# The first weight piece of the next stage, taken in by the stage in front at nine joints

### What is the reference?

```python
def hawk_dilated_layer(x, ...):                 # layer 1
    h = rms_norm(x, norm_g) @ w_in              # (512,1024) @ (1024, HAWK_IN)
    ym = memory_attention(qm, rms_norm(mem, mem_norm_g), w_mem_kv)
    yb = dilated_attention(q, k, v)
    y = concat([ya * silu(za), yb * silu(zb), ym * silu(zm)])     # width 1792
    return x + y @ w_out

def nsa_layer(x, ...):                          # layer 2
    o = g0 * compressed + g1 * selected + g2 * window             # attention
    y = concat([o * silu(z), ym * silu(zm)])                      # width 1280
    return x + y @ w_out

def second_block(x, ...):                       # layers 3 and 4
    for l in range(2):
        q, k, v, cb, cc, cu, qm, gates = split(x @ w_in[l])
        y_attn = diff_attention(rope(q), rope(k), v, lam)
        y_conv = short_gated_conv(cb, cc, cu, conv_w[l])
        y_mem = memory_attention_2(qm, mem, w_mem_kv[l])
        g = sigmoid(gates)
        merged = g[0] * (y_attn @ w_br_attn[l]) + g[1] * (y_conv @ w_br_conv[l]) + g[2] * (y_mem @ w_br_mem[l])
        x = layer_norm(ALPHA * x + merged @ w_out[l])
        x = layer_norm(ALPHA * x + grouped_moe(x))
```

### What does the change do?

The nine joints are: memory attention to the q projection (three times), dilated attention to the output product, selected attention to the output product, differential attention to the merge of the branches (twice), merge to the output product (twice). At each of them the stage in front now loads the first weight piece into a room of its own (tiles that are free by then), rounds and splits it on ScalarE and VectorE at a fixed unit of its loop (`head.at`; before the last merge step in the merge), and TensorE runs the first row of products (k = 0) as its last work in that stage. For the output products the first rows of the activations are rounded and split there as well. The second piece, which still goes to slot 1, is started once the last product of the stage in front is done. The new stage begins with row k = 1, without idle products. Among the expert weights that the second block fetches ahead, one room of eight moves from the first fetch to the last one.

```diff
+def load_head(sp, s, head):
+    for i, (dst, src) in enumerate(head.loads):
+        sp.dma_start(dst, src).then_inc(s.head_loaded[i], 16)
+
+def round_head(act, s, head):
+    for k in range(head.ks):
+        act.wait_ge(s.head_loaded[k // 2], 16)
+        act.activation(as_r(head.hi[:, k, :]), head.lo[:, k, :], ACT.Copy).then_inc(s.head_rounded, 1)
+    for raw, hi in head.y:
+        act.activation(as_r(hi), raw, ACT.Copy).then_inc(s.head_rounded, 1)
+
+def split_head(dve, s, head):
+    for k in range(head.ks):
+        dve.wait_ge(s.head_rounded, k + 1)
+        dve.tensor_tensor(as_r(head.lo[:, k, :]), head.lo[:, k, :], as_r(head.hi[:, k, :]).bitcast(F32), ALU.subtract).then_inc(s.head_split, 1)
+    for i, (raw, hi) in enumerate(head.y):
+        dve.wait_ge(s.head_rounded, head.ks + i + 1)
+        dve.tensor_tensor(as_r(raw), raw, as_r(hi).bitcast(F32), ALU.subtract).then_inc(s.head_split, 1)
+
+def begin_head(pe, s, head):
+    pe.wait_ge(s.head_split, head.ks + len(head.y))
+    head.product(pe, 0)
...
 def projection(...):
-            idle_products(pe, m, 4 if ahead or early else 11)
+            if not head:
+                idle_products(pe, m, 4)
...
                         for k in (2 * pair, 2 * pair + 1):
-                            pe.wait_ge(s.first_split, k + 1)
+                            if head and k == 0:
+                                continue
+                            if not head:
+                                pe.wait_ge(s.first_split, k + 1)
...
 def output_product(...):
-            idle_products(pe, m, 4)
...
                 if q == 0:
-                    for k in range(ks):
-                        pe.wait_ge(s.y_split, k + 1)
-                        pe.wait_ge(s.first_split, k + 1)
+                    w_hi, w_lo = head.hi, head.lo
+                    for k in range(1, ks):
...
 def column_attention(...):
+            if head.free is not None:
+                sp.wait_ge(s.scores_ready, cnt.pieces[head.free + 1])
+            load_head(sp, s, head)
+            sp.wait_ge(s.multiplied, cnt.products[n_units])
+            start_second(sp, m, head)
...
-            if early:
-                for place in (1, 2):
-                    wait_left(sp, max(k for k in range(n_units) if k % n_buf == place))
-                start_first(sp, m, early)
...                                                          # TensorE, last in the stage
+            begin_head(pe, s, head)
...                                                          # VectorE, in its loop over the units
+                if k == head.at:
+                    split_head(dve, s, head)
...                                                          # ScalarE, in its loop over the units
+                if k == head.at:
+                    if head.y:
+                        act.wait_ge(s.out_taken, sum(j <= k - lag - 2 for j in outs))
+                    round_head(act, s, head)
...
 def merge_branches(...):
+            load_head(sp, s, next_head)
+            sp.wait_ge(s.read, 4 * len(pieces))
+            start_second(sp, m, next_head)
...
+            pe.wait_ge(s.gated, 4 * len(steps))
+            begin_head(pe, s, next_head)
...
+            act.wait_ge(s.added, 8)
+            round_head(act, s, next_head)
...
+            split_head(dve, s, next_head)
             merge(len(steps) - 1)
...                                                          # where the heads are made
+            head = head_start(m, w, HAWK_COLS["q"], hi, lo, 4, column_products(m, hi, lo, xT), (4, 4), at=1)
+            head = head_start(m, a["hawk_w_out"][0], 0, hi, lo, first[1], token_products(m, hi, lo, yT, y_hi), second,
+                              y=[(yT[k], y_hi[k]) for k in range(first[1])], free=3 * DIL_GROUPS - 1, at=3 * DIL_GROUPS + 1)
+            head = head_start(m, a["nsa_w_out"][0], 0, hi, lo, first[1], token_products(m, hi, lo, y, y_hi), second,
+                              y=[(y[k], y_hi[k]) for k in range(first[1])], free=3 * 9 + 4, at=4 * 9 + 4 - 4)
+            head = head_start(m, w, IN2["q"], cc, cb, 4, column_products(m, cc, cb, xT), (4, 4), at=1)
+            head = head_start(m, w, IN2["gates"] + D, hi, lo, 4, column_products(m, hi, lo, xT), (4, 4), free=7, at=2 * DA_HEADS)
```

More of the change, by code:

```diff
@@ L180, in rows_of, with head_start @@
     return w[k0 * P:(k0 + ks) * P, col:col + n].rearrange("(k p) n -> p k n", p=P)
[L183 to L190, removed]
+HEAD_SIGNALS = ("head_loaded*2", "head_rounded", "head_split")
+def head_start(m, w, col, hi, lo, ks, product, second, y=(), free=None, at=None):
+    return bag(hi=hi, lo=lo, ks=ks, product=product, y=y, free=free, at=at,
+               loads=[(lo[:, k:min(k + 2, ks), :], rows_of(w, k, min(2, ks - k), col, 512)) for k in (0, 2)],
+               second=[(weight_part(m, 1)[1][:, k:min(k + 2, second[1]), :], rows_of(w, second[0] + k, min(2, second[1] - k), col, 512))
+                       for k in (0, 2)])
@@ L191, in start_first, with start_second, take_second @@
+def begin_head(pe, s, head):
+    pe.wait_ge(s.head_split, head.ks + len(head.y))
+    head.product(pe, 0)
+def start_second(sp, m, head):
+    for i, (dst, src) in enumerate(head.second):
         sp.dma_start(dst, src).then_inc(m.early[i], 16)
     m.n_early += 1
-def take_first(sp, m, loaded):
+def take_second(sp, m, loaded):
     for i in range(2):
         sp.wait_ge(m.early[i], 16 * m.n_early)
-        sp.sem_inc(loaded[i], 16)
+        if loaded[i] is not None:
+            sp.sem_inc(loaded[i], 16)
@@ new lines, in column_products, with product, token_products @@
+def column_products(m, hi, lo, x):
+    def product(pe, k):
+        for j in range(4):
+            mm = three_passes(pe, m.ps[:, j * BANK:(j + 1) * BANK], (hi[:, k, j * P:(j + 1) * P], lo[:, k, j * P:(j + 1) * P]),
+                              (x.hi[:, k, :], x.lo[:, k, :]), k == 0, False)
+        return mm
+    return product
+def token_products(m, hi, lo, y, y_hi):
+    def product(pe, k):
+        for t in range(TT):
+            toks = slice(t * P, (t + 1) * P)
+            mm = three_passes(pe, m.ps[:, t * BANK:(t + 1) * BANK], (y_hi[k][:, toks], y[k][:, toks]), (hi[:, k, :], lo[:, k, :]), k == 0, False)
+        return mm
+    return product
@@ L256, in products @@
         job = plan[n].job
-        x, (hi, lo) = job.get("x", xT), weight_part(m, slot)
+        x, (hi, lo) = job.get("x", xT), (head.hi, head.lo) if head and n == 0 and slot == 0 else weight_part(m, slot)
         bank = (4 * (n % 2) + j) * BANK
@@ L294, in _ @@
                         continue
-                    if n == 0 and slot == 0 and early:
+                    if n == 0 and head:
+                        if slot:
+                            take_second(sp, m, s.weights_loaded[2:4])
                         continue
@@ L416, in _ @@
                     mm.then_inc(s.pair_read, 1)
-                for pair in range(2 if narrow(job) else 0):
+                by_pair = narrow(job) or (head and n == 0)
+                for pair in range(2 if by_pair else 0):
                     pe.wait_ge(s.weights_split[1], 2 * wn + pair + 1)
@@ L436, in take_turned @@
                                        scale=job["turn"].scale).then_inc(s.hi_taken, 1)
-            for k in range(4):
+            for k in range(0 if head else 4):
                 act.wait_ge(s.first_loaded[k // 2], 16)
@@ L685, in _ @@
         def _(act):
[L686 to L691, removed]
+            for k in range(head.ks, K):
+                act.activation(as_r(y_hi[k]), yT[k], ACT.Copy).then_inc(s.y_rounded, 1)
             if rider.act:
@@ L742, in _ @@
                 w_hi, w_lo = weight_part(m, q % 2)
[L743 to L748, removed]
+                for k in range(k0, k0 + ks) if n == 0 and q else ():
+                    dve.wait_ge(s.y_rounded, k - head.ks + 1)
+                    dve.tensor_tensor(as_r(yT[k]), yT[k], as_r(y_hi[k]).bitcast(F32), ALU.subtract).then_inc(s.y_split, 1)
                 if q:
@@ L1261, in memory_pairs, with memory_heads_64 @@
     return units
-def memory_heads_64(nc, m, qms, kms, vm, yT, first, early):
+def memory_heads_64(nc, m, qms, kms, vm, yT, first, head):
     column_attention(nc, m, memory_pairs(m, qms, kms, vm, gated_by(yT, first), lambda h: 1024 * (h % 2), 2048), 2, 2, 3, 3, "alone",
-                     early=early, n_keys=3)
+                     head=head, n_keys=3)
 def lru_rider(sb, m, a, xa, yT, steps):
@@ L1425, in hawk_layer @@
                 ], ahead=True, rider=rider)
-            memory_heads_64(nc, m, qms, kms, vm, restT, 4, first_loads(m, w, 4, HAWK_COLS["q"]))
+            hi, lo = (flat(xa[:, :, :])[:, half * 4 * SEQ:(half + 1) * 4 * SEQ].rearrange("p (k n) -> p k n", k=4) for half in range(2))
+            head = head_start(m, w, HAWK_COLS["q"], hi, lo, 4, column_products(m, hi, lo, xT), (4, 4), at=1)
+            memory_heads_64(nc, m, qms, kms, vm, restT, 4, head)
         with Tensors(nc) as sb1:
@@ L1434, in hawk_layer @@
```

(42 more changed lines are left out.)

87 lines of the change are left out of this document (40 added, 47 removed).

### Where does the old version spend its time?

How to read it: one execution, slowest core, us unless ns; L and a number is a source line. 1 busy time by engine, 2 the same in 40 slices (tenths; PEclk the granted TensorE clock), 3 DMA queues, 4 the chain that set the end, 5 groups by cost and what they waited for, 6 DMA issues and landing times. The chain is left out here.

```text
span 3151.4 us, 35626 instructions
## 1 busy us (share of the span) xinstructions
PE 2965.2 (94%) x13732; PEld 2326.6 (74%) x13732; DVE 1905.8 (60%) x2847; ACT 1139.2 (36%) x1973; POOL 347.9 (11%) x476
## 2 busy tenths in 40 slices
PE   7989999899999899999999899999999999989997
PEld 6768867687666777776787688868677678767885
DVE  5653335453586445665545788855575564668887
ACT  3351032221563212162002577731215300257774
POOL 0120021000451002220000300100121000011001
PEclk9999999899999999999999999999999999999999
DMA  3312302233802222202235699833220223569995
GB/s 118 98 54 87 103 26 71 72 101 96 339 1 88 87 80 84 81 10 78 88 94 203 261 398 405 354 104 99 71 81 14 80 82 96 195 242 360 406 401 197
DMA packets 155502, 465.17 MB, mean 148 GB/s; under 512 B 17190, under 2 KB 34760, under 8 KB 129992
## 3 DMA queue, kind: packets, MB, share of 16 engines
q1 hardware_dynamic: 146552, 430.94, 38.2%
q0 software_dynamic: 8784, 31.99, 2.7%
HBM read 413.08 MB, written 49.81 MB: 147 GB/s over the span
## 5 line engine op out<-in xcount | busy, mean ns | idle before, releaser
L167 DVE CAST weights_r<-weights 128x1024 fp32r<-128x1024 f32 (+4 forms) x248 | 205.9, 830 | 648.1 <-DMA weights<-in_w_in 210.5
L154 PE MATMUL ps<-x_cols_hi_r,weights_r 128*128 128x512 f32 x896 | 361.7, 404 | 4.2 <-DVE weights_r L355 2.7
L169 DVE TENSOR_TENSOR weights_r<-weights,weights_r 128x1024 fp32r<-128x1024 f32 (+4 forms) x248 | 359.2, 1448 | 8.5
L155 PE MATMUL ps<-x_cols_lo_r,weights_r 128*128 128x512 f32 x896 | 357.2, 399 | 0.0
L156 PE MATMUL ps<-x_cols_hi_r,weights_r 128*128 128x512 f32 x896 | 357.0, 398 | 0.0
L1132 POOL TENSOR_SCALAR weights<-weights,weight 128x256 f32<-128x256 f32 (+3 forms) x304 | 151.8, 519 | 640.9 <-DVE weight L1023 399.3
L154 PEld LDWEIGHTS ps<-x_cols_hi_r,weights_r 128*128 128x128 f32 x896 | 170.4, 190 | 50.7 <-issue 4.6
L155 PEld LDWEIGHTS ps<-x_cols_lo_r,weights_r 128*128 128x128 f32 x896 | 170.7, 190 | 42.0 <-issue 1.4
L1073 ACT ACTIVATE weights<-weights,minus_top 128x256 f32<-128x256 f32 (+3 forms) x304 | 166.8, 551 | 96.2 <-DVE minus_top L986 96.2
L156 PEld LDWEIGHTS ps<-x_cols_hi_r,weights_r 128*128 128x128 f32 x896 | 170.3, 190 | 41.8
L154 PE MATMUL ps<-hawk_xT_hi_r,weights_r 128*128 128x512 f32 x384 | 154.1, 401 | 6.8 <-DVE weights_r L169 5.5
(11 more groups left out here) (585 smaller groups left out, 6854.2 us busy)
## 6 DMA issues: line engine op xcount, KB each, us to landing
weights<-in_w_in SPq DMA_DIRECT2D x76, 512.0 KB, 4.0
weights<-in_hawk_w_in SPq DMA_DIRECT2D x52, 512.0 KB, 3.9
weights<-in_w_in SPq DMA_DIRECT2D x26, 1024.0 KB, 5.4
x_cols_hi<-in_w_exp_gate SPq DMA_DIRECT2D x22, 1024.0 KB, 7.3
x_cols_lo<-in_w_exp_up SPq DMA_DIRECT2D x18, 1024.0 KB, 8.8
attn_T<-in_w_exp_down SPq DMA_DIRECT2D x18, 1024.0 KB, 8.9
weights<-in_w_exp_down SPq DMA_DIRECT2D x16, 1024.0 KB, 8.2
block_x<-expert_x_rows SPq DMA_DIRECT2D x31, 512.0 KB, 9.0
```

Of the source, the lines that this page charges most:

```text
L154: pe.matmul(out, as_r(left[1]), as_r(right[0]), start=start, stop=False)
L155: pe.matmul(out, as_r(left[0]), as_r(right[1]), start=False, stop=False)
L167: dve.tensor_copy(as_r(hi), lo).then_inc(rounded, 1)
L169: dve.tensor_tensor(as_r(lo), lo, as_r(hi).bitcast(F32), ALU.subtract).then_inc(done, 1)
```

### How long did it take before?

| | |
|---|---|
| median of 3 runs | 3155.29 us (3147.18 to 3156.29) |
| the profiled execution's own time | 3153.02 us |
| its span, granted clock | 3151.4 us, 0.98 |
| TensorE busy | 2965.2 us (94%) |
| VectorE busy | 1905.8 us (60%) |
| ScalarE busy | 1139.2 us (36%) |
| GpSimd busy | 347.9 us (11%) |
| DMA | 465.17 MB, mean 148 GB/s |

### Did it help?

New time over old: 0.9976, so close to no change.

The change runs in 3144.49 us (median of 19, 3135.39 to 3151.09) against 3151.17 us before (median of 19): ratio 0.9976, 95% interval 0.9966 to 0.9987, or about 7.6 us. By its median that is a gain, and one within 0.3%; the medians themselves differ by 6.7 us. The profiled execution of the change took 3140.64 us with a span of 3138.2 us; that of before had a span of 3151.4 us.

What follows compares the result with a forecast made beforehand. TensorE, busy 94% of the span, was taken to bound the kernel, standing still at the joints. Gains of 9 us at two merge joints and 10.6 us at seven attention joints, about 19 us, gave 3136 us, between 3122 and 3153.

Steps and rivals of the forecast that it cites:

- The merge to the output product gains 4.5 us, twice: Two joints from merge to output product: second row 3.7 to 5 us after the products instead of 8.9; gain 9 us.
- Behind an attention TensorE is slow already, so that the row costs 5.1 us there: Seven joints behind attentions: products 0.43 us apart; row 5.1 us plus 0.9 barrier against 8.2 to 9.1, gaining 2.2 to 3.1 each.
- Half of the split is lost in the memory, dilated and selected attentions, little behind the differential one: Seven attentions: VectorE's split, 2.50 us for four rows, half lost except differential; leaves 1 us thrice, 1.5 twice, 2.3 twice.
- the 1.5 us that were to remain at the dilated and the selected joint: Dilated and selected attention to output product: gain left after half the split, with activations' rows, is lost; 1.5 us each.
- The strongest way to the other side: Attentions: splits and piece waits wholly on their chains, 21 us, clock falling at barriers; 3168 us; slower by over 0.3%: 0.08.

### Why was the prediction wrong in size?

The prediction was 3136 us, a gain of about 19 us; measured were 3144.5 us, a gain of about 7.6 us (ratio 0.9976, interval 0.9966 to 0.9987). The direction held, the size did not. That the time still lies between 3122 and 3153 us is in part luck: both what the joints give back and what the attentions lose were set too low, and the two errors work against each other. Besides, the forecast started from 3155.29 us, the median of three runs, where 19 runs give 3151.17 us.

The main cause: the split of the first weight piece (VectorE's subtraction of the rounded part, row by row), moved into the attentions in front, stands in VectorE's ordered stream ahead of work that TensorE waits for. In the trace of the change TensorE was idle for 2.75 us in the fourth layer's memory attention and for 2.79 us in the third layer's differential attention, and the product behind each gap ran at a granted clock of 0.50 for most of its time, in 3.48 and 4.08 us instead of 1.88 and 2.42 us. The stages of the memory attention grew by 6.0 to 6.7 us and those of the differential attention by 6.7 us, of which the new row of products (twelve matmuls of the next stage) explains about 2 us. With only the split one step later in the two differential attentions the first of these stages fell from 79.0 to 74.4 us and the kernel to a ratio of 0.9939 (0.9916 to 0.9961); with only the split spread out in the memory attentions these stages fell from 27.5 to 23.3 us in layers 3 and 4 and the kernel to 0.9952 (0.9934 to 0.9969, which overlaps the interval of the change, so that the stages show it and not the whole). Both still had the head, its loads and its row.

Point by point:

- *The merge to the output product gains 4.5 us, twice.* Right: the second row starts 3.6 us after the merge's products end instead of 9.0 us, 5.4 us less. VectorE's split before the last merge step cost TensorE nothing that the trace shows: its first moved product follows the merge's last one 0.23 us later.
- *Behind an attention TensorE is slow already, so that the row costs 5.1 us there.* Wrong. The products of 0.43 us each were read as half clock, but in the kernel before the window 2227.60 to 2231.30, with the last eight products of the fourth layer's memory attention, has a granted clock of 1.00:

```profile
2227.60:2231.30 3.70, 3.65 (x10) 1.39 (x8) 1.46 (x4) 0.41 (x1) 0.00 (x0) 1.00 0.59 230
```

  They are products of plain f32; the rounded operands of the dense stages go at 0.23 us apart at the same clock. The Trainium skill, in "FP8 and Floating Point Precision", section "TensorE Precision Notes", says that true FP32 takes four passes through the array; the trace agrees in kind, with 0.43 us for each of the two instructions of a product. The row took 2.8 us in front, and the stage behind the barrier lost the 3.4 us at half clock that it had begun with before (an estimated 1.7 us of time, half of them). So the stages behind the joints became 51.9 us shorter; less the row in the seven attentions in front, about 14 us, that is 38 us, where the forecast had 24 to 31 us (9 us, and 2.2 to 3.1 us seven times).
- *Half of the split is lost in the memory, dilated and selected attentions, little behind the differential one.* This is the step that failed: 1.25 us (half of 2.50) at a memory joint and at most 0.8 us (3.1 less 2.3) at a differential one were set down, and 4.2 us (27.5 to 23.3) and 4.6 us (79.0 to 74.4) came back when the split was moved. Over the seven attentions some 24 us were lost, where the forecast took off 5 to 11 us. The split was priced by VectorE's own time for it, 2.50 us. Left out were VectorE's wait for ScalarE's rounding in front of it (1.67 us), the late start of the next scan or mix, and the clock. In the differential attention the scans are done by then, but the mix of the last weights is not, and the split stood ahead of it. With TensorE kept busy by idle products in that gap, the split left in place, the product took 2.42 us again and the stage 77.3 us, in both such stages of one execution: 1.7 us of the 4.6 us are the clock, and 2.9 us are left for the delay. The Trainium skill says in "TensorE: Matmul & The Clock Gate", section "What's actually happening", that the clock follows how busy TensorE has recently been; this run agrees, since the same late product kept its clock. The Trainium skill, in "TensorE: Matmul & The Clock Gate", section "Architectural detail: the array is 16× 32×32, not 1× 128×128", calls the queues of ScalarE and VectorE strict FIFO; the trace agrees: GpSimd had the weights ready at 1413.84, but VectorE's mix of them started at 1416.10, as the split ended. One more slip is small: the 1.5 us that were to remain at the dilated and the selected joint do not come out of the terms, as half of a split twice as long, 2.5 us, leaves at most 0.6 us.
- *The strongest way to the other side: the splits and the waits for their pieces lie wholly on the attentions' chains, and the clock falls at each barrier.* Its first part was the true mechanism: the splits were to cost 21 us, and some 24 us were lost. Its time for the whole kernel, 3168 us, was too high, as the joints gave back more than was forecast. Two of its parts did not come. In none of the attentions did ScalarE wait for a piece to land. And the clock did not fall at the barriers of the nine joints, where TensorE is idle for just 0.9 us; it fell inside the attentions, as behind the gaps of 2.75 and 2.79 us.
- *Not seen:* the output product behind the selected attention became only 1.3 us shorter where the others became 6.9 to 7.0 us shorter. Its early start uncovered two waits of VectorE, for the small loads of the tables (4.0 us) and for a weight piece issued behind them. In the change this stage took 63.0 us. With the piece issued ahead of the small loads it took 65.7 us, with VectorE's product that needs the small loads one step later 61.2 us, and with both 58.6 us. With these and the moves of the split the kernel took 3121.42 us, ratio 0.9899 (0.9861 to 0.9937): about what a change with its work in the right places is worth.

That the dilated and the selected attention lose to the split as well is likely (2.5 and 3.0 us longer, 2 us of it the row), but was not tried by itself; the clock in these stages differs between executions by as much.

### What carries over to other kernels?

Work that is moved off a barrier into the stage in front has to be placed in the order of each engine it uses: look for a stretch in which that engine waits for a later product, and split the work to fit it, rather than counting the engine's idle share. Price a delay of TensorE's inputs with the clock behind the gap, and look at the granted clock of a window before calling a slow pitch half clock. When a stage starts earlier, ask which of its loads and waits were hidden only by the late start.

### What did the runs show of the hardware?

The same stage with the same instructions can spend a long stretch at half clock in one execution and none in another. The differential attention of layer 3, the same in two kernels, is shown first from the kernel with the split moved in the memory and differential attentions and the weight piece issued ahead of the small loads, then from the one with the same moves and VectorE's product that needs the small loads one step later:

```profile
1339.90:1414.30 74.40, 71.51 (x396) 55.05 (x396) 53.73 (x188) 49.30 (x156) 16.83 (x32) 1.00 0.08 24
```
```profile
1343.70:1432.10 88.40, 85.50 (x396) 66.90 (x396) 54.17 (x188) 50.05 (x156) 16.74 (x32) 0.83 0.07 20
```

That is 14 us more for one stage, at a granted clock of 0.83: 30.7 us of it were at half clock, from 1.1 us after its start. Both executions have the same idle time of TensorE, 1.5 us at the barrier in front and no gap of over 0.9 us inside the stage. The ten runs of the second kernel lie between 3118.25 us at a mean granted clock of 0.984 and 3156.84 us at 0.972. A gap does not always cost the clock either: in the first layer's memory attention with the split spread out, TensorE is idle for 2.4 us before the transposes in each execution; in one the clock stayed full and the stage took 22.2 us, in another it fell for 3.4 us and the stage took 23.5 us. And in all four kernels with the split one step later in the differential attentions the differential attention of layer 4 had 3.4 to 6.8 us at half clock near its start, and took 75.9 to 77.5 us; in the four others it had none there. What sets the one or the other was not tried; it is why stage times at a known clock carry the verdicts here more than the medians do.
